# Two-layer streaming-encoder trunk on one core: first tiles of two more norms taken over six column blocks together, and another order of work in the out stage

### What is the reference?

```python
for i in range(DEPTH):                                   # DEPTH = 2
    x = x + 0.5 * swiglu(rmsnorm(x, ln_ffn1[i]), w_ffn1_gu[i], w_ffn1_down[i])
    h = rmsnorm(x, ln_mix[i])
    if i % 2 == 0:                                       # forgetting heads | stick-breaking heads
        x = x + even_mixer(h, w_in_even[j], b_forget[j], w_out_even[j])
    else:                                                # chunked rel-bias heads | sliding-window heads
        x = x + odd_mixer(h, w_in_odd[j], rel_bias[j], sinks[j], w_out_odd[j])
    x = x + 0.5 * swiglu(rmsnorm(x, ln_ffn2[i]), w_ffn2_gu[i], w_ffn2_down[i])
    gate = jax.nn.sigmoid(rmsnorm(x, ln_ple[i]) @ w_ple_gate[i])
    x = x + gate * (p[i] @ w_ple_proj[i])
return rmsnorm(x, ln_final)
```

### What does the change do?

In every gate-up after the first norm (before, only in norm 4) products of column blocks 0 to 5 are done for both first tiles, and then blocks 6 and 7 for tile 0, the column sums, and blocks 6 and 7 for tile 1. In norm 4 the column sums came after both tiles before; they now come between. In the out stage VectorE leaves out the weight splitting after a residual addition where an even attention step comes next, which leaves it to the splitting at that step's end. TensorE puts the transposes of a softmax head, which came right after `out_half`, behind the values of the next step.

```diff
@@ VectorE, mixer_out
                     dve.tensor_tensor(xT[:, m], ps[:, out_bank(ph.layer, m), 0:SEQ], xT[:, m], ALU.add).then_inc(half_resid, 1)
-                    advance(2 * (ph.c0 + RING))
+                    if not any(i < 2 * HEADS and i % 2 == 0 for i in out_slots(ph.layer, m + 1)):
+                        advance(2 * (ph.c0 + RING))
@@ TensorE, gate_up
-                if norm == 4:
+                if norm:
                     chunk_ready(c0)
                     for ks in (range(KD - 2), range(KD - 2, KD)):
                         for n in range(2):
...
                             if k == KD - 1:
                                 mm.then_inc(tile_done, 1)
-                    column_sums(norm)
-                for r in range(norm == 4, 1 if norm else 0):
-                    chunk_ready(c0 + r)
-                    for n in range(2):
-                        bank = 2 * r + n
-                        reuse(bank)
-                        tile8(bank, (c0 + r) % RING, n * P, xs, KD * norm if (r, n) == (0, 0) else None, xs_lo,
-                              form=wide_product)
-                        if (r, n) == (0, 0):
-                            column_sums(norm)
+                                if n == 0:
+                                    column_sums(norm)
@@ TensorE, attention_step
+            behind_values = []
+
...
                 if i >= 4 and i % 2 == 0:
                     values_pair(g - 4)
+                if behind_values:
+                    middle(behind_values.pop())
                 if i < n and i % 2 == 0:
...
                 if tile is not None:
                     tile()
-                if late:
+                if late and is_sb[g - 1]:
                     middle(g - 1)
+                elif late:
+                    behind_values.append(g - 1)
```

### Where does the old version spend its time?

The page is one execution under the profiler, slowest core; times in us unless marked ns, Lnnn a source line. Parts: engine busy times, 40 slices in busy tenths (PEclk is TensorE's granted clock), DMA queues, the critical chain, the costliest instruction groups (busy, mean ns, idle before and its releaser), DMA issues.

```text
span 1039.9 us, 18263 instructions
## 1 busy us (share of the span) xinstructions
PE 1028.7 (99%) x6596; PEld 922.2 (89%) x6596; DVE 757.4 (73%) x1350; ACT 588.3 (57%) x1001; POOL 51.7 (5%) x100
## 2 busy tenths in 40 slices
PE   9999999999999999999999999999999999999997
PEld 8888888999888888888998888889997888888897
DVE  5988765768658887765888787657666787786566
ACT  6666545546646665554666565445664665654463
POOL 1000001000011000000110000000000200000000
PEclk9999999999999999999999999999999999999999
DMA  9675457784316655457647554578633375645741
GB/s 319 219 233 163 142 159 211 218 268 134 125 52 201 204 179 180 131 167 230 215 141 238 194 185 139 144 206 276 207 92 121 124 238 195 198 128 151 204 165 41
DMA packets 225383, 185.52 MB, mean 178 GB/s; under 512 B 3664, under 2 KB 223536, under 8 KB 225200
## 3 DMA queue, kind: packets, MB, share of 16 engines
q1 hardware_dynamic: 222832, 180.94, 55.5%
q10 hardware_dynamic: 2496, 3.86, 1.0%
HBM read 183.59 MB, written 1.07 MB: 178 GB/s over the span
## 4 chain that ended last, share of the span: by engine, by line
PE 97%; DVE 1%; issue 1%; ACT 1%; DVEq 0%; POOL 0%; ACTq 0%; POOLq 0%
PE ps L1430 42%; PE ps L1435 22%; PE ps L1341 5%; PE ps L1342 4%; PE ps L1343 4%; PE ps L1350 4%; PE ps L1545 2%; PE ps L1546 2%; PE ps L1547 2%; PE ps L1351 2%; PE ps L1621 1%; PE ps L1634 1%; PE ps L1662 1%; PE ps L1640 1%; PE ps L1789 1%
## 5 line engine op out<-in xcount | busy, mean ns | idle before, releaser
L898 DVE TENSOR_TENSOR wsp<-raw,wsp 128x1024 fp32r<-128x1024 f32 (+1 forms) x381 | 416.4, 1109 | 61.4 <-ACT wsp L591 60.7
L591 ACT ACTIVATE wsp<-raw 128x1024 fp32r<-128x1024 f32 (+1 forms) x381 | 354.5, 958 | 24.1 <-PE ps L1343 19.9
L1430 PE MATMUL ps<-xsA,wsp 128*128 128x512 f32 x976 | 232.8, 391 | 0.0
L1430 PEld LDWEIGHTS ps<-xsA,wsp 128*128 128x128 f32 x976 | 179.3, 188 | 34.9
L1430 PE MATMUL ps<-hff,wsp 128*128 128x512 f32 x616 | 145.0, 390 | 0.0
L1430 PEld LDWEIGHTS ps<-hff,wsp 128*128 128x128 f32 x616 | 113.8, 188 | 22.8
L1435 PEld LDWEIGHTS ps<-xsA,wsp 128*128 128x128 f32 x976 | 125.0, 191 | 4.6
L1435 PE MATMUL ps<-xsA,wsp 128*128 128x256 f32 x976 | 126.8, 283 | 0.0
L913 DVE TENSOR_TENSOR sq<-ps,sq 128x512 f32<-128x512 f32 x88 | 60.5, 687 | 87.5 <-ACT sq L607 87.1
L607 ACT ACTIVATE sq<-ps 128x512 f32<-128x512 f32 x88 | 51.9, 590 | 110.8 <-PE ps L1435 109.2
L653 ACT ACTIVATE xsA<-xT,gains 128x256 fp32r<-128x256 f32 x48 | 24.4, 508 | 135.2 <-DVE xT L1047 120.4
(11 more groups left out here) (217 smaller groups left out, 1425.5 us busy)
## 6 DMA issues: line engine op xcount, KB each, us to landing
raw<-in_w_ffn_gu_dram SPq DMA_DIRECT2D x87, 1024.0 KB, 5.1
raw<-in_w_ffn_down_dram SPq DMA_DIRECT2D x64, 704.0 KB, 4.7
raw<-in_w_in_even_dram SPq DMA_DIRECT2D x11, 1024.0 KB, 5.5
raw<-in_w_in_odd_dram SPq DMA_DIRECT2D x9, 1024.0 KB, 5.3
raw<-in_w_ple_gate_dram SPq DMA_DIRECT2D x8, 1024.0 KB, 5.9
raw<-in_w_out_even_dram SPq DMA_DIRECT2D x4, 1024.0 KB, 5.1
raw<-in_w_out_odd_dram SPq DMA_DIRECT2D x4, 1024.0 KB, 5.7
raw<-in_w_ple_proj_dram SPq DMA_DIRECT2D x2, 1024.0 KB, 5.0
```

The lines of the kernel that those rows point to most:

```text
L591: act.activation(wsp[:, s, 0, half * n:(half + 1) * n], raw[:, s, half * n:(half + 1) * n], ACT.Copy).then_inc(hi, 1)
L898: dve.tensor_tensor(wsp[:, s, 1, sl], raw[:, s, sl], wsp[:, s, 0, sl].bitcast(F32), ALU.subtract).then_inc(lo, 1)
L1430: pe.matmul(ps[:, bank, :], whi, moving.rearrange("p s t -> p (s t)"), start=first and i == 0, stop=False)
```

### What were the times without the change?

| | |
|---|---|
| median of 3 runs | 1041.66 us (1041.18 to 1042.16) |
| the profiled execution's own time | 1041.61 us |
| its span | 1039.9 us |
| granted TensorE clock, mean | 0.999 |
| busy: TensorE matmul / VectorE / ScalarE / GpSimd | 99% / 73% / 57% / 5% |

### Faster or slower?

Run time stayed within half a per cent, down by 0.17%.

The changed kernel takes 1039.84 us, the median of 20 runs (1039.21 to 1040.27), against 1041.41 us for the kernel before, also of 20 runs (1041.13 to 1042.16). The ratio is 0.9983, with a 95% interval of 0.9977 to 0.9989. The medians differ by 1.57 us, or 0.15%; the ratio of 0.9983 puts the gain at 0.17%, about 1.8 us. Either way it is clear of noise and short of the 2.1 us that 0.2% would be.

The account below looks back on a forecast made before the run. TensorE was taken to bound the kernel, busy for 99% of the span. Norms 2 and 6 win 1.9 us, the out stage 0.5 us, norm 4 loses 0.15 us: 2.3 us off 1041.66, so 1039.4 us, range 1038.6 to 1040.9.

Parts of the forecast that it names:

- That only TensorE's short waits can be won: Whole kernel: TensorE is busy for 99% of the span, so only its own short waits can be won.
- About 0.95 us in each of norms 2 and 6: First two tiles of norms 2 and 6: time lost to blocks 6 and 7 and the last square, together 1.9 us.
- Norm 4 loses about 0.15 us: Norm 4: column sums come 0.7 us earlier, just when GpSimd's last addition ends, costing about 0.15 us.
- Shorter waits for probabilities in the out stage win 1.2 us: Layer 1's out stage: transposes' waits of 0.81 and 1.19 us become about 0.4 us each, a win near 1.2 us.
- Layer 0's out stage stayed as it was: Layer 0's out stage: no change, as its heads are stick-breaking and nothing is left to split there.
- The last pair of heads loses 0.7 us: Layer 1's out stage: back-to-back transposes, the second needing the bank ScalarE frees 1.06 us after the first began; about 0.7 us lost.
- faster by over 0.2%: Whole kernel: a time below the bound of 1039.6 us, chance 0.6; within 0.2% had 0.38, slower 0.02.
- The way to the other side: Earlier transposes each wait a whole ScalarE copy and column sums hold TensorE in all three norms, ending at 1042.2 us.

### Why the prediction held, and which of its terms were too small

**The main cause.** The kernel became 1.57 us faster (1041.41 to 1039.84 us, ratio 0.9983, 0.9977 to 0.9989) because in norms 2 and 6 TensorE no longer stands still for the last two column blocks of the stream and for the last addition of squares. With the new order in these two norms alone the kernel took 1039.78 us against 1041.75 us, 1.97 us less; each of the two stretches, from the first product of these tiles to the first of the next chunk, fell by 1.0 us (in norm 2 from 7.09 to 6.09 us). The rest of the change nearly cancels in the trace: the first gate-up of layer 1 (norm 4) lost 0.27 us and layer 1's out stage won 0.21 us.

**That only TensorE's short waits can be won: held.** TensorE is busy for 99% of the span in both kernels, and what one stretch of it gained arrived undiminished at the next: the changed kernel was 1.33 us ahead at the end of norm 2's tiles and 1.42 us ahead at the first product of norm 4. The Trainium skill, in "Perfetto Trace Analysis" under "Optimization Strategy", advises to look for the gaps on the limiting engine and at what blocks it there; this trace agrees, as the listed waits (norms 2 and 6, the out stage) were where time could be won. Their length didn't give the gain, though: TensorE's matmul waits list 0.27 us for norm 2 where the stretch gave back 0.99 us.

**About 0.95 us in each of norms 2 and 6: held.** It was 0.99 and 1.00 us, and 1.03 and 1.00 us counted sixteen products further. The prediction put it down to blocks 6 and 7 and the last addition of squares together. With only the column sums moved behind both tiles, norm 2 won 0.28 us by that longer count, so that much was the sums and 0.75 us the blocks. In the changed kernel the sums start at 318.89 us without a wait.

**Norm 4 loses about 0.15 us: too small, it lost 0.27 us.** The mechanism was right: the sums now come just as GpSimd's last addition ends. The wait itself is indeed about 0.15 us: the sums start at 533.68 us, where an undisturbed product would have started near 533.53. But the four small matmuls then take 0.47 us to the next product in place of 0.37 us. The prediction counted the wait and not the slower restart. The stretch up to the next chunk grew by 0.33 us, of which 0.06 us is no loss: the slower product behind the sums was there before too, but just past its end. With norm 4's sums back behind both tiles the stretch went from 6.38 to 6.06 us, counted sixteen products further from 10.07 to 9.80 us, and the kernel was 2.33 us faster than the one before (ratio 0.9977, 0.9968 to 0.9986).

**Shorter waits for probabilities in the out stage win 1.2 us: held.** The two waits of 0.81 and 1.19 us won 0.34 + 0.81 = 1.15 us, and the two that remain at the next heads' transposes are 0.39 us each, as forecast. Layer 0's out stage stayed as it was, also as forecast: the changed kernel was 0.33 us ahead at the column sums before it (196.09 against 196.42 us) and 0.34 us at the first product after it (313.94 against 314.28 us).

**The last pair of heads loses 0.7 us: too small, it lost 0.94 us.** The two sets of transposes stand back to back and the second waits 0.72 us for ScalarE to empty the bank, as forecast. The distance of the two is 1.27 us, though, and not the 1.06 us up to the end of ScalarE's copy: the copy starts 0.63 us after the first set in place of 0.57 us, and 0.15 us pass from its end (796.85 us) to the second set (797.00 us). That is 0.21 of the 0.24 us missed. With this pair's transposes put back ahead of the values the stage went from 15.93 to 15.00 us. So the stage gave 0.21 us, where the prediction had 0.5 us.

**What the sum missed as a whole.** The four parts in the traces make 1.97 us, against 2.3 us forecast: 0.12 us more was lost in norm 4 and 0.29 us less won in the out stage, against 0.13 us more won in norms 2 and 6. The timing (1.57 us by the medians, 1.8 us by the ratio) agrees with 1.97 us within the interval of 0.11% to 0.23%, or 1.2 to 2.4 us. The time of 1039.84 us lies in the range of 1038.6 to 1040.9 us. The chance of 0.6 on "faster by over 0.2%" leaned the wrong way: the gain is 0.17% by the ratio, though the interval doesn't exclude 0.2%. With both losses sized right the forecast would have been a gain of 1.8 us, short of the 2.1 us that the bound asks for. The way to the other side that the prediction named, a whole copy of ScalarE before each of the earlier transposes and sums that hold TensorE in all three norms, showed in one set of transposes (0.72 us) and in one norm of the three.

**What the prediction didn't say.** It took VectorE's part (a weight's low part moved behind the logits) and TensorE's (transposes moved behind the values) as one joint gain on the waits. They go after the same waits. With VectorE's part alone the stage took 15.01 us and the kernel 1040.63 us against 1041.75 us, 1.12 us faster; with both parts and the old norms it took 1041.47 us, 0.28 us faster. In the traces TensorE's reordering takes back 0.93 of the 1.13 us that VectorE's part wins. With VectorE's part and the new norms kept, and the last head's transposes put back ahead of the values, the kernel was 2.98 us faster than the one before; no other kernel here gained as much.

**Left open.** TensorE's part alone, without VectorE's, wasn't tried, and neither was VectorE's part alone together with the new norms. The 0.4 us between the new norms alone (1.97 us) and the whole change (1.57 us) lies within the two intervals; the traces show 0.06 us of it.

### What carries over to other kernels?

Where several outputs accumulate over inputs that become ready one after another, do all outputs over the early inputs first and come to the late inputs last: two tiles over six of eight blocks put 2.1 us of ready work ahead of blocks whose lateness cost 0.75 us in all. Before moving work in front of a wait, look at what it separated where it stood: values between two sets of transposes were hiding ScalarE's copy of the bank, and taking them out cost 0.94 us. When two parts of a change attack the same wait, time each alone; here one part won 1.12 us alone and 0.28 us, within the noise, together with the other. When a stretch is compared between two orders of work, end it where both have done the same work: a slower product behind the column sums fell inside the stretch in one order and outside it in the other, and added 0.06 us to a loss of 0.27 us.

### What did the runs show of the hardware?

- A wait of TensorE costs more than the idle time that the trace lists. In norm 4 some 0.15 us of waiting became 0.27 us lost. In norm 2 of the kernel before 0.27 us is listed on the products and 0.31 us on the weight load of the sums, 0.58 us, where 0.99 us was to be had. Read from starts, a block of products takes 0.35 us in a run, but 0.78 us up to block 6 (316.05 to 316.83 us) and 0.57 us from there to block 7 (317.40 us). The Trainium skill, in "Perfetto Trace Analysis" under "Tensor Engine Instruction (MATMUL, LD_WEIGHTS)", says that the end of a matmul is worked out and not observed. This trace fits that: the product before block 6 is shown to end at 316.57 us, though in an undisturbed run the next one starts some 0.16 us before such an end.
- Small matmuls between long ones have a price of their own without any wait: the column sums between two tiles take 0.36 us (318.89 to 319.25 us in the changed kernel), and the products of the block behind them 0.08 us more than usual. It is so wherever the sums stand: behind norm 4's sums of the kernel before, which close the tiles, the first product is shown with 0.48 us, where 0.39 us is the median of its sixteen.
- The first product of the stream starts at 8.97 us in the trace of the kernel before, at 8.67 us in the changed one and at 9.28 us in the one with the norms alone, all with the same code ahead of it. In some of these traces the transposes of the input wait for its transfer, 0.2 us in the changed kernel and 0.7 us in the one with the last pair put back. Differences of spans between two single traces of this kernel hold such a start of up to 0.6 us; differences of stretches don't.
